# One step of a two-layer hybrid decoder: page numbers read earlier, a row load in pieces, one projection moved

**Profiler page.** One profiled execution on the slowest core, in us unless ns is written; L12 is line 12 of the kernel. 1 busy time (PEld: TensorE's weight loads), 2 busy tenths in 40 slices (PEclk: granted clock), 3 DMA queues, 4 the chain that ended last, 5 costly groups with the idle time before them and its releaser, 6 DMA issues.

```text
span 1105.7 us, 23747 instructions
## 1 busy us (share of the span) xinstructions
PE 1017.0 (92%) x7646; PEld 955.9 (86%) x7646; DVE 604.8 (55%) x1386; ACT 523.7 (47%) x966; POOL 749.3 (68%) x1081
## 2 busy tenths in 40 slices
PE   4999878989999999999989997899889999999995
PEld 4998758788899999999989975687879899999995
DVE  1769545456667545521356794455566775554124
ACT  3343535445465555543354334534445656555334
POOL 5778524434678788898847783343438788888984
PEclk9999989999899989999999998899999999999998
DMA  8875477422255745555356536664223355454542
GB/s 294 262 261 164 133 245 245 131 107 93 78 170 183 277 134 162 164 171 172 116 191 217 177 101 199 225 240 151 77 77 115 127 163 168 156 170 161 182 142 94
DMA packets 78151, 185.12 MB, mean 167 GB/s; under 512 B 9282, under 2 KB 42434, under 8 KB 77506
## 3 DMA queue, kind: packets, MB, share of 16 engines
q1 hardware_dynamic: 69522, 167.02, 45.6%
q10 hardware_dynamic: 8352, 15.59, 4.3%
q0 software_dynamic: 144, 0.89, 0.2%
HBM read 170.90 MB, written 12.57 MB: 166 GB/s over the span
## 4 chain that ended last, share of the span: by engine, by line
POOL 65%; issue 33%; POOLq 1%; DMA 1%; ACT 0%; SPq 0%
POOL w_lo L602 59%; POOL hid L625 3%; POOL res L623 2%; POOL res L632 0%; DMA wch<-weights_in 0%; DMA table<-page_table_in 0%; POOLq L596 0%; POOLq L620 0%; POOLq L155 0%; ACT w_hi L1051 0%; POOL hid L626 0%; POOL hid L623 0%; SPq L474 0%; POOLq L608 0%; POOLq L612 0%
## 5 line engine op out<-in xcount | busy, mean ns | idle before, releaser
L602 POOL TENSOR_TENSOR w_lo<-wch,w_hi 128x256 fp32r<-128x256 f32 x940 | 681.7, 761 | 345.1 <-ACT w_hi L1051 341.4
L674 PE MATMUL proj<-x_hi,w_hi 128*128 128x290 f32 (+1 forms) x1248 | 382.1, 306 | 25.7 <-POOL w_lo L602 24.0
L675 PE MATMUL proj<-x_hi,w_lo 128*128 128x290 f32 (+1 forms) x1248 | 372.6, 299 | 0.0
L676 PE MATMUL proj<-x_lo,w_hi 128*128 128x290 f32 (+1 forms) x1248 | 371.6, 298 | 0.0
L1051 ACT ACTIVATE w_hi<-wch 128x1024 fp32r<-128x1024 f32 x235 | 247.3, 1054 | 144.2 <-PE proj L697 76.0
L674 PEld LDWEIGHTS proj<-x_hi,w_hi 128*128 128x128 f32 x1248 | 237.8, 191 | 33.1 <-issue 18.8
L675 PEld LDWEIGHTS proj<-x_hi,w_lo 128*128 128x128 f32 x1248 | 238.5, 191 | 0.8
L676 PEld LDWEIGHTS proj<-x_lo,w_hi 128*128 128x128 f32 x1248 | 238.4, 191 | 0.0
L695 PE MATMUL proj<-hid_hi,w_hi 128*128 128x288 f32 x352 | 104.3, 296 | 0.0
L697 PE MATMUL proj<-hid_lo,w_hi 128*128 128x288 f32 x352 | 103.6, 294 | 0.0
L696 PE MATMUL proj<-hid_hi,w_lo 128*128 128x288 f32 x352 | 103.3, 293 | 0.0
(11 more groups left out here) (287 smaller groups left out, 1588.9 us busy)
## 6 DMA issues: line engine op xcount, KB each, us to landing
wch<-weights_in SPq DMA_DIRECT2D x235, 512.0 KB, 3.7
pg<-slc_pages_in SPq DMA_DIRECT2D x128, 128.0 KB, 2.4
pg<-cmp_pages_in SPq DMA_DIRECT2D x96, 128.0 KB, 2.9
wn<-win_in SPq DMA_DIRECT2D x4, 2048.0 KB, 8.6
win_out<-wn ACTq DMA_DIRECT2D x4, 2048.0 KB, 7.7
pg<-cmp_pages_in ACTq DMA_DIRECT2D x32, 128.0 KB, 4.2
hid<-w_in SPq DMA_DIRECT2D x2, 1024.0 KB, 5.5
kv_out<-kv ACTq DMA_DIRECT2D x2, 864.0 KB, 4.7
```

Source lines behind the costliest of these rows:

```text
L602: last = nc.gpsimd.tensor_tensor(lo[:, cols], raw[:, cols], hi[:, cols].bitcast(F32), ALU.subtract)
L674: mm(ps, hi[:, kb], x[0][:, kb, 0:n], start=kb == 0, stop=False)
L675: mm(ps, lo[:, kb], x[0][:, kb, 0:n], start=False, stop=False)
L676: last = mm(ps, hi[:, kb], x[1][:, kb, 0:n], start=False, stop=kb == KD - 1)
```

**Timings so far.**

| | before |
|---|---|
| median of three runs | 1104.51 us (1102.54 to 1109.21) |
| the profiled execution, its own time | 1107.52 us |
| span of its trace | 1105.7 us |
| TensorE matmuls busy | 1017.0 us, 92% |
| VectorE busy | 604.8 us, 55% |
| ScalarE busy | 523.7 us, 47% |
| GpSimd busy | 749.3 us, 68% |
| granted TensorE clock, mean | 0.977 |

**Task.**

```
z = x @ w_in                        # conv branch, q, k, v, gates
A = silu(LN(depthwise_conv(glu(z)))) @ w_conv_out
k_cmp, v_cmp = compress(paged rows) # MLP over 32 rows, stride 16
o_cmp, p = attention(q, k_cmp, v_cmp)
idx = top_k(p @ overlap)            # 64-row blocks
o_slc = attention(q, the selected rows of the paged cache)
o_win = attention(q, the last 512 rows)
B = (gated sum of o_cmp, o_slc, o_win) @ w_attn_out
x = LN(ALPHA * x + (sigmoid(gA) * A + sigmoid(gB) * B) @ w_o)
x = LN(ALPHA * x + (silu(x @ w_gate) * (x @ w_up)) @ w_down)
```

**Change tried.** Page numbers of batch 3 are read ahead of the first weight load of the layer body, those of batch 4 two loads later, and batch 5's just ahead of its own loads. A window load is issued as four loads of one sequence each, between four weight loads in turn. Two projections instead of one stand ahead of the last compression product (`second(layer, 3)`), and one fewer at the first place of group 0. The load of the conv state comes eight chunks later.

```diff
-FILLS = {("g", 0): (2, 2, 1), ...
+FILLS = {("g", 0): (1, 2, 1), ...
...
-        win_in = Signal("win_in", 2, 16, ahead=False)
+        win_in = Signal("win_in", 2, 16 * DEC_B // 2, ahead=False)
...
+            def read_numbers(i, first=0, n=2 * PAGES):
+
+                return [sp.value_load(table[0:1, bass.ds((i % 4) * 2 * PAGES + j, 1)], min_val=0, max_val=POOL - 1)
+                        for j in range(first, first + n)]
+
-            def load_pages(layer, i, first=0, n=2 * PAGES):
+            def load_pages(layer, i, first=0, n=2 * PAGES, numbers=None):
...
+                if numbers is None:
+                    numbers = read_numbers(i, first, n)
+                if first == 0:
+                    user, back = before(i, 8, PG_SLOTS)
+                    sig, count = page_user(user)
+                    wait_alone(*sig(layer, count - back * sig.per_layer))
+                for j, page in zip(range(first, first + n), numbers):
+                    sp.dma_start(pg[:, slot, bass.ds(j, 1)], source[bass.ds(layer, 1), bass.ds(page, 1)].rearrange(
+                        "a b p n -> p (a b) n")).then_inc(pages_in[slot].sem, 16)
...
+            def load_window(layer, gr, rows=range(DEC_B // 2)):
+                if rows[0] == 0:
+                    wait_alone(*gpv_done(layer, gr))
+                    wait_alone(*win_stored(layer, gr))
+                for b in rows:
+                    sp.dma_start(wn[:, b:b + 1], win[bass.ds(layer, 1), 4 * gr + b:4 * gr + b + 1].rearrange(
+                        "a b p n -> p (a b) n")).then_inc(win_in.sem, 16)
...
+                numbers = {3: read_numbers(3)}
                 for j in range(LEAD, CHUNKS):
                     load_chunk(layer, j)
 
+                    if j == EARLY + AHEAD - 2:
+                        numbers[4] = read_numbers(4)
                     if j == EARLY + AHEAD - 1:
-                        for i in range(3, 6):
-                            load_pages(layer, i)
+                        load_pages(layer, 3, numbers=numbers[3])
+                        load_pages(layer, 4, numbers=numbers[4])
+                        load_pages(layer, 5)
...
-                    if j == EARLY + AHEAD + 5:
-                        load_window(layer, 1)
+                    n = j - (EARLY + AHEAD + 5)
+                    if 0 <= n < 4:
+                        load_window(layer, 1, [n])
...
-                    if more and n == 2 * PAGES:
-                        load_window(layer + 1, 0)
+                    if more and 0 <= n - 2 * PAGES < 8 and n % 2 == 0:
+                        load_window(layer + 1, 0, [(n - 2 * PAGES) // 2])
+                    if more and n == 2 * PAGES + 8:
                         load_past(layer + 1)
...
                 compress(layer, 3)
                 second(layer, 2)
+                fill(layer)
                 fill(layer)
                 second(layer, 3)
...
                 second_out(layer, 2)
+                fill_out()
                 fill_out()
                 second_out(layer, 3)
```

More of the change, by code:

```diff
@@ L72 @@
 PG_SLOTS = 3
-READ_AHEAD = 16
 SMALL = {}
@@ L97 @@
 JOBS = [("g", 0)] + [("u", n) for n in range(4)] + [("g", 1)] + [("u", n) for n in range(4, 8)]
-FILLS = {("g", 0): (2, 2, 1), ("u", 0): (0, 1, 1), ("u", 1): (0, 0, 1), ("u", 2): (0, 1, 1), ("u", 3): (0, 0, 0), ("g", 1): (1, 1, 1),
+FILLS = {("g", 0): (1, 2, 1), ("u", 0): (0, 1, 1), ("u", 1): (0, 0, 1), ("u", 2): (0, 1, 1), ("u", 3): (0, 0, 0), ("g", 1): (1, 1, 1),
          ("u", 4): (0, 1, 2), ("u", 5): (0, 0, 2), ("u", 6): (0, 2, 1), ("u", 7): (0, 1, 0)}
```

**After the run.** Change in run time: -3.0%.

The changed kernel takes 1072.15 us (median of four runs, 1071.24 to 1075.83); the kernel before took 1106.86 us beside it. The ratio is 0.9695, with a 95% interval of 0.9649 to 0.9741: faster by 3.0%, or some 34 us. The prediction was 1086.5 us with a range of 1080 to 1097.

What follows compares the result with a forecast made beforehand. TensorE, busy 92% of the span, was taken to bound the kernel where the change acts. Gains of 15.3 + 6.6 = 21.9 us at most, less about 4, gave 18 us: 1104.5 - 18 = 1086.5 us, range 1080 to 1097.

Steps and rivals of the forecast that it cites:

- SyncE's reading of 16 page numbers: Before the selected pages: 9.1 us without an issue; read earlier, batch 5 ends 9 us or more sooner, about 136.
- The weight loads behind the readings: Strongest way to slower: three held-back loads make TensorE miss a block per layer, about 1116 us; slower by over 1%: 0.04.
- 21.9 us at most: Whole gain before deductions: 15.3 us of page waits plus 6.6 us from the moved projection.
- 15.3 us of waits for pages: TensorE's first group of sample scores: stops for the second selected-page batch in two layers, most of 15.3 us removed.
- 6.6 us ahead of the compression products: Before the last compression product: the projection moved ahead fills a 3.3 us stop in each layer, 6.6 us more.
- The 4 us taken off: Deduction of about 4 us for softmax waits that come into the open when TensorE arrives earlier.
- should cost nothing that shows: Row load in four pieces: adds three issues each time, with no visible cost claimed.

**Why the prediction was half the gain.**

**Main cause.** Half of the gain comes from reading the page numbers ahead, so that the selected pages are issued earlier and TensorE no longer waits for them. With that alone the kernel took 1088.68 us instead of 1105.48, 16.8 us less. The moved projection on top of it brought 10.3 us (to 1078.41), the four-piece row load with the later conv state 6.3 us (to 1072.15): 33.3 us together, in this order.

**What was right.** The prediction said that SyncE's reading of 16 page numbers, 9.1 us without an issue, made the second batch of selected pages late, and that its loads would end at about 136 us. They ended at 134.0, TensorE's two waits for them (7.5 and 6.1 us) went, and so did the two stops of 3.3 us ahead of the last compression product. The weight loads behind the readings were feared to come late; the three ahead of the pages were issued up to 96.8 us instead of 90.1, and no stop of TensorE followed.

**The step that failed: the sum "21.9 us at most".** It added idle times only: 15.3 us of waits for pages, which were the waits of the weight load (the matmuls themselves stood idle for 13.5 us), and 6.6 us ahead of the compression products. Two costs of the same stops were left out.

The first is the half clock behind them, about 9 us. In the kernel before, the granted clock was 0.50 in the stretch behind the page wait, 1.2 GHz of 2.4, and a score of 512 columns took 1.07 us there and 0.60 us elsewhere; the conv mean behind the other stop took 3.7 and 4.2 us in the two layers instead of 2.2. Filled with idle matmuls, the same stops left the conv mean at 2.2 us and the scores at 0.63 us a matmul, with no page loaded earlier, and the stretches behind the four stops were 9 us shorter. The Trainium skill, in "TensorE: Matmul & The Clock Gate", Part 1 on the clock gate, says of this that the default state is throttled and activity releases the throttle, between 1.2 and 2.4 GHz; the trace agrees, with 0.50 behind the stop and 1.00 in the same stretches without it.

The second is overlap, 3.8 us. The page wait stood in the middle of a group's scores. At full clock the group's 24 score matmuls were busy for 4.69 us with the wait among them and for 2.80 us without it. So with the page numbers alone, the first scores took 2.8 us a layer where they had taken 14.1 and 13.3: 21.8 us, of which 13.5 were the stops, 4.5 the clock and 3.8 the overlap. In the changed kernel TensorE comes to the scores earlier, and in layer 0 they take 4.0 us, so part of the overlap is lost again there; in layer 1 they take 2.8 us.

With these, the same stops were worth 13.5 + 6.6 + 9 + 3.8 us, some 33 us, not 21.9. With the early page numbers and the moved projection but the row load left whole, the kernel took 1078.41 us: 27.1 us arrived and some 6 came back. That the idle time of the two kernels differs by 20.3 us, close to the sum, is partly luck, as it also holds the stop of 3.2 us that the whole row load caused, which the sum did not have. What the clock alone is worth in whole time was not settled: the kernel before with its stops partly filled had a ratio of 0.9992 (0.9976 to 1.0009), and what TensorE gains ahead of late pages it waits away again.

**The 4 us taken off.** They stood for waits on the softmax. In size this was about right while the projection stood in its old place, but by another wait: with the numbers alone, 21.8 us were won at the scores and 16.8 in all, so 5 us came back, as waits of TensorE for ScalarE's readout of projections (2.16 us in each layer) and what followed. The moved projection takes one readout away from there, and so it is worth more with early pages (10.3 us) than alone (7.7 us), where the wait for pages only grew, from 7.5 to 9.2 us. In the changed kernel these stops are gone, and TensorE waits 0.3 and 1.4 us for the block importance, which VectorE works out from a softmax. VectorE, which had waited up to 13.1 us for TensorE's block sums of the first group, no longer waits there. This is the kind of wait that was foreseen, with 1.7 us of the 4.

**The second step that failed: the four-piece row load "should cost nothing that shows".** It was priced by its three more issues, and not by the stage in which it stands, so its gain stood at nothing. Whole, with the conv state at once behind it, it held up one weight load in layer 0 to 9.1 us instead of 3.7, and TensorE stopped for 3.2 us and ran on at half clock. Put back into the changed kernel, the two loads cost 6.3 us; the whole row load alone cost 2.8 us by the medians, with a stop of 2.1 us, and how the 6.3 us part between the two loads is not settled. The Trainium skill, in "DMA: Bandwidth & Descriptors", section "Queues, rings and completion order", says that SyncE has one ring on each DMA engine and that descriptors are taken in ring order, though a later one may finish its write first. The trace agrees as far as it shows: the weight load behind 2 MB and the conv state landed late while DMA was full (398 and 415 GB/s).

**What to carry to other kernels.**

Price a stop of TensorE by the stop, by the slower matmuls behind it and by the overlap that it cuts: compare the mean duration of the same matmul, and the busy time of the same group, behind a stop and elsewhere before the sum is called a bound. A queue that issues loads in order should do its slow register reads where a delay of the loads behind them is harmless, and not ahead of the loads that are waited for. A large load that nobody needs soon can still be on the path by the small, urgent load behind it; look for the stop some microseconds after its issue.

**What was not expected of the hardware.**

Reading 16 numbers from an on-chip table into registers kept SyncE from issuing for 9.1 us, 0.57 us a number, longer than the issue of the 16 loads that use them (8.5 us).

A group of 24 score matmuls took 2.80 us in one go and 4.69 us with a wait in its middle, the wait itself not counted and the clock full in both.

Whether the clock falls could not be read from a stop's length. Behind a stop of 1.81 us the scores ran at full clock. In the gate and up stage of layer 0 it fell to 0.54 behind a stop of 3.22 us in the kernel before, and stayed at 1.00 behind one of 3.13 us in the same place in the kernel with the filled stops. In the kernel with the early page numbers alone, it fell in the stretch behind the 2.16 us stop of layer 0:

```profile
148.00:152.00 4.00, 1.84 (x15) 1.75 (x14) 3.00 (x7) 3.23 (x6) 0.26 (x1) 0.97 0.32 130
152.00:156.00 4.00, 4.00 (x20) 3.87 (x20) 3.53 (x7) 3.57 (x6) 4.00 (x5) 0.60 0.99 394
```
